# GpSimd negates the high parts of the weight pairs from the first forget slab on, with another slot table and order, in a hybrid RG-LRU and HGRN2 block

### What does this kernel compute?

```python
u = rmsnorm(x, pre_norm_w)                           # x: 1 x 1024 x 1024
p = einsum('bsd,de->bse', u, w_in)                   # w_in: 1024 x 6144
lru_x, lru_gate, q, f_raw, v, hgrn_gate = split(p, 6)
xc = causal_depthwise_conv(lru_x, conv_w, conv_b)
y_lru = rg_lru(xc, ...) * silu(lru_gate)             # two gate products, a scan over time
f = lb + (1 - lb) * sigmoid(f_raw)
o = hgrn2_chunked(silu(q), 1 - f, v, log(f))         # 8 heads, chunks of 64, a state per head
y_hgrn = rmsnorm(o, gnorm_w) * silu(hgrn_gate)
out = x + rmsnorm(concat(y_lru, y_hgrn) @ w_out, post_norm_w)
```

### What does the change do?

From the first forget pair on, GpSimd itself writes -hi into lo, in two halves of 128x1024, and ScalarE does it for the pairs and gates before. The slot table from the fifteenth pair on is another one, and the tiles of w_out and their order follow it. The third gate group comes before the second forget slab, the second pair of value tiles is computed by halves of the contraction, so that the first half's pair is released in the middle, and around the fifth slab the transpose of the gate comes before that of the keys. On ScalarE the copy of the keys of head 3 comes after the logarithm of head 4.

```diff
 SLOT = [0, 1, 2, 3, 0, 1, 2, 3, 0, 1,
-        0, 1, 2, 3, 0, 1, 2, 0, 1, 3,
-        0, 1, 2, 3]
+        0, 1, 2, 3, 1, 2, 0, 1, 2, 3,
+        1, 2, 0, 3]
...
+BY_POOL = ENTRY["F", 0]
...
             if name == "V":
-                return (first_half_done, 1) if j == 2 else (prod_done, JOB["V", 4 * (j // 2) + 3] + 1)
+                return (prod_done, JOB["V", 2 * j + 1] + 1) if j % 2 else (first_half_done, j // 2 + 1)
...
-                for i, nj in ((1, ("q", 10)), (0, ("q", 11)), (3, ("V", 2)), (2, ("V", 3))):
+                for i, nj in ((3, ("q", 10)), (0, ("q", 11)), (2, ("V", 2)), (1, ("V", 3))):
...
                 def low_part(e):
-                    pool.wait_ge(minus_high, e - RAW + 1)
-                    to = gwl if name == "G" else lo[SLOT[PAIR[name, j]]]
+                    to, high_to = (gwl, gwh) if name == "G" else (lo[SLOT[PAIR[name, j]]], hi[SLOT[PAIR[name, j]]])
+                    if e < BY_POOL:
+                        pool.wait_ge(minus_high, e - RAW + 1)
+                    else:
+                        pool.wait_ge(*landed(e, False))
+                        for half in range(2):
+                            negated[0] += 1
+                            TS(to[:, half], high_to[:, half], -1.0, None, ALU.mult).then_inc(pool_minus_high, 1)
+                        pool.wait_ge(pool_minus_high, negated[0])
                     pool.dma_start(to[:], source(e), accum_op=ALU.add).then_inc(landed(e, True)[0], 16)
...
                 high("q", 5)
                 high("F", 1)
+                low("q", 5)
                 pool.wait_ge(own_scanned, KD)
...
-                low("q", 5)
                 low("F", 1)
                 high("q", 6)
                 high("q", 7)
-                high("F", 2)
                 low("q", 6)
                 low("q", 7)
+                high("F", 2)
                 low("F", 2)
...
-                    if last:
-                        minus_part("F", 0)
...
-                    elif last:
-                        minus_part("q", 4)
...
-                minus_part("q", 5)
-                minus_part("F", 1)
                 for h in range(NH):
                     table(SIGMOID)
-                    if h:
+                    if h and h != 4:
                         keys_by_token(h - 1)
...
+                    elif h == 4:
+                        keys_by_token(3)
                     hist_decay(h)
-                    if h == 1:
-                        minus_part("q", 6)
-                        minus_part("q", 7)
-                        minus_part("F", 2)
...
-                high_out(1)
-                high_out(3)
-                act.wait_ge(state_done, NH)
-                high_out(2)
+                high_out(3)
+                high_out(2)
+                act.wait_ge(state_done, NH)
+                high_out(1)
...
                     forget(h)
+                    if h == 4:
+
+                        dve.wait_ge(gate_transposed, 2)
+                        TT(chunks(HGG), chunks(mix[0]), par[:, GN].unsqueeze(2).to_broadcast([P, NH, P]),
+                           ALU.mult).then_inc(hgrn_gate_ready, 1)
                     if 2 <= h < 6:
                         state(h - 2)
...
-                    if h == 4:
-
-                        dve.wait_ge(gate_transposed, 2)
-                        TT(chunks(HGG), chunks(mix[0]), par[:, GN].unsqueeze(2).to_broadcast([P, NH, P]),
-                           ALU.mult).then_inc(hgrn_gate_ready, 1)
-                    if h == 1:
+                    if h == 0:
                         gate_group(2)
...
-                values(2)
-                values(3)
+                for half in range(2):
+                    value_tile(2, 0, [half])
+                    value_tile(2, 1, [half])
+                    value_tile(3, 0, [half])
+                    ins = value_tile(3, 1, [half])
+                    if half == 0:
+                        ins.then_inc(first_half_done, 1)
                 slab("F", 0)
                 transposed(GT[0], (gate_silu_ready, 1), (factor_squared, KD))
+                gate_group(2)
                 slab("F", 1)
                 keys_t(0, (queries_ready, 1))
-                gate_group(2)
                 slab("F", 2)
...
                 slab("F", 4)
-                keys_t(3, (keys_by_token_ready, 3))
+                transposed(GT[1], (gate_silu_ready, 2), (keys_by_token_ready, 3))
                 state(2, st0, (state_read, 2))
-                transposed(GT[1], (gate_silu_ready, 2), (keys_by_token_ready, 4))
+                keys_t(3, (hgrn_gate_ready, 1))
                 gate_group(4)
                 slab("F", 5)
-                keys_t(4, (hgrn_gate_ready, 1))
+                keys_t(4, (keys_by_token_ready, 4))
```

More of the change, by code:

```diff
@@ L138, in build @@
         o2h, o2l = sb("o2h", [P, T], F32R), sb("o2l", [P, T], F32R)
-        WOh = {1: sb("WOh1", [P, 4, D], F32R)}
+        WOh = {2: sb("WOh2", [P, 4, D], F32R)}
         G, YH, OT, XO = sb("G", [P, T]), sb("YH", [P, T]), sb("OT", [P, D]), sb("XO", [P, D])
@@ L183, in build @@
         sb("keep_K", [P, T])
-        WOh[2] = sb("WOh2", [P, 4, D], F32R)
+        WOh[1] = sb("WOh1", [P, 4, D], F32R)
         sb("keep_KEt", [P, (before_QO - 4 * T - 16 * D) // 4])
@@ L237, in build @@
         half_high, half_low = sems("half_high half_low")
-        minus_high, prod_done = sems("minus_high prod_done")
+        minus_high, pool_minus_high, prod_done = sems("minus_high pool_minus_high prod_done")
         x_scaled, tap0_ready, taps_added = sems("x_scaled tap0_ready taps_added")
@@ L383, in _ @@
                 n = [0]
-                TT = pool.tensor_tensor
+                TT, TS = pool.tensor_tensor, pool.tensor_scalar
+                negated = [0]
                 def step(ins):
@@ L427, in _ @@
                 pool_tmp = [der[:, TMP + i] for i in range(8)]
-                TS = pool.tensor_scalar
                 def series(ks):
@@ L762, in _ @@
                         A(QO[:], mix[0][:], ACT.Copy).then_inc(queries_ready, 1)
+                    elif h == 4:
+                        keys_by_token(3)
                     hist_decay(h)
-                    if h == 1:
-                        minus_part("q", 6)
-                        minus_part("q", 7)
-                        minus_part("F", 2)
[L768 to L780, removed]
+                assert negated[0] == BY_POOL
                 def exps(n):
@@ L1224, in low_out @@
                 def low_out(n, half):
-                    i = (1, 3, 2)[n]
+                    i = (3, 2, 1)[n]
                     dve.wait_ge(wout_high, n + 1)
@@ L1509, in mean_squares @@
                     M(mix[1][:, t], ones1[:], o2s[:, t], start=True, stop=True).then_inc(mean_squares_done, 1)
-                WO_AT = {0: 0, 1: 1, 2: 3, 3: 2}
+                WO_AT = {0: 0, 1: 3, 2: 2, 3: 1}
                 def out_part(m, cs):
@@ L1588 @@
     wo = np.ascontiguousarray(np.asarray(w_out)[0].reshape(4, 4, P, D).transpose(0, 2, 1, 3))
-    wo = np.ascontiguousarray(wo[[0, 1, 3, 2]])
+    wo = np.ascontiguousarray(wo[[0, 3, 2, 1]])
     post_w = np.ascontiguousarray(np.asarray(post_norm_w))
```

### Where does the old version spend its time?

One profiled execution on the slowest core, in us unless ns is written; L12 is line 12 of the kernel. 1 busy time (PEld: TensorE's weight loads), 2 busy tenths in 40 slices (PEclk: granted clock), 3 DMA queues, 4 the chain that ended last, 5 costly groups with the idle time before them and its releaser, 6 DMA issues.

```text
span 416.8 us, 4656 instructions; the slowest of 8 cores (414.7 to 416.8 us)
## 1 busy us (share of the span) xinstructions
PE 405.4 (97%) x1910; PEld 335.0 (80%) x1910; DVE 230.1 (55%) x243; ACT 246.6 (59%) x229; POOL 56.3 (14%) x99
## 2 busy tenths in 40 slices
PE   8999999999999999999999989989999999999994
PEld 7887888888888888888888768878888888888673
DVE  2797986495696239457145141542515639364762
ACT  4694679556995387792467827474576317206611
POOL 0003680020020101002401112012000100000000
PEclk9999999999999999999999999999999999999998
DMA  7974929558259467525798996867935318726201
GB/s 207 322 233 156 191 52 227 133 102 300 58 87 215 148 151 168 127 58 109 208 189 242 220 260 163 226 112 216 246 83 151 66 36 253 252 103 205 98 0 50
DMA packets 11109, 66.94 MB, mean 161 GB/s; under 512 B 1616, under 2 KB 1616, under 8 KB 4944
## 3 DMA queue, kind: packets, MB, share of 16 engines
q0 software_dynamic: 7488, 50.33, 50.4%
q1 hardware_dynamic: 3456, 16.30, 12.4%
q10 hardware_dynamic: 144, 0.00, 0.0%
HBM read 66.11 MB, written 0.52 MB: 160 GB/s over the span
## 4 chain that ended last, share of the span: by engine, by line
PE 88%; DMA 9%; ACT 1%; issue 1%; DVE 0%; DVEq 0%; SPq 0%; ACTq 0%
PE prod L1328 29%; PE prod L1340 21%; PE mix L1389 10%; PE mix L1340 7%; PE prod L1275 6%; DMA hi<-pairs 5%; PE prod L1521 4%; DMA lo<-pairs 3%; PE mix L1328 3%; PE prod L1516 2%; PE prod L1414 2%; PE mix L1427 1%; DMA R<-xT 1%; PE mix L1405 1%; PE mix L1398 1%
## 5 line engine op out<-in xcount | busy, mean ns | idle before, releaser
L1328 PE MATMUL prod<-xh,hi 128*128 128x512 f32 x208 | 81.3, 391 | 0.0
L1328 PE MATMUL prod<-xh,lo 128*128 128x512 f32 x208 | 81.0, 389 | 0.0
L1328 PE MATMUL prod<-xl,hi 128*128 128x512 f32 x208 | 80.9, 389 | 0.0
L562 ACT ACTIVATE lo<-hi 128x2048 fp32r<-128x2048 f32 x22 | 41.8, 1908 | 43.6 <-DMA hi<-pairs 43.6
L1340 PE MATMUL prod<-hi,xh 128*128 128x512 f32 x128 | 50.5, 394 | 0.0
L1340 PE MATMUL prod<-lo,xh 128*128 128x512 f32 x128 | 49.9, 390 | 0.0
L1340 PE MATMUL prod<-hi,xl 128*128 128x512 f32 x128 | 49.8, 389 | 0.0
L1328 PEld LDWEIGHTS prod<-xh,lo 128*128 128x128 f32 x208 | 39.0, 188 | 8.2
L1328 PEld LDWEIGHTS prod<-xh,hi 128*128 128x128 f32 x208 | 39.1, 188 | 8.0
L1328 PEld LDWEIGHTS prod<-xl,hi 128*128 128x128 f32 x208 | 39.1, 188 | 8.0
L419 POOL DMA_DIRECT2D lo<-pairs x22 | 19.0, 881 | 130.5 <-ACT lo L562 130.5
(11 more groups left out here) (236 smaller groups left out, 727.7 us busy)
## 6 DMA issues: line engine op xcount, KB each, us to landing
hi<-pairs POOLq DMA_DIRECT2D x22, 1024.0 KB, 8.1
lo<-pairs POOLq DMA_DIRECT2D x22, 1024.0 KB, 9.7
WO<-w_out SPq DMA_DIRECT2D x4, 2048.0 KB, 10.7
gwh<-gates POOLq DMA_DIRECT2D x4, 512.0 KB, 8.5
gwl<-gates POOLq DMA_DIRECT2D x4, 512.0 KB, 6.1
raw<-pairs SPq DMA_DIRECT2D x3, 512.0 KB, 16.3
XC<-xT SPq DMA_DIRECT2D x3, 512.0 KB, 13.0
I<-xT SPq DMA_DIRECT2D x2, 512.0 KB, 8.6
```

Source lines behind the costliest of these rows:

```text
L562: A(lo[i][:], hi[i][:], ACT.Copy, scale=-1.0).then_inc(minus_high, 1)
L1328: ins = M(product(g)[:, half * HALF:(half + 1) * HALF], w[:, i % 2, k], u[:, half, k], start=(first and k == 0), stop=(last and k == KD - 1))
```

### How long did it take before?

| | |
|---|---|
| time, median of 3 runs | 420.02 us (419.76 to 420.17) |
| the profiled execution's own time | 418.54 us |
| its span, slowest core (core 5) | 416.8 us |
| spans of the eight cores | 414.7 to 416.8 us |
| TensorE busy | 405.4 us, 97% of the span |
| VectorE busy | 230.1 us, 55% |
| ScalarE busy | 246.6 us, 59% |
| GpSimd busy | 56.3 us, 14% |
| ScalarE writes -hi into lo, 22 times | 41.8 us, 1908 ns each |
| GpSimd's waits for ScalarE's lo before a low DMA | 130.5 us |
| chain that ended last | TensorE 88%, DMA 9%, ScalarE 1% |

### Faster or slower?

Run time went up by 8.5%.

The changed kernel takes 456.2 us (median of four executions) against 420.0 us: ratio 1.0847, 95% interval 1.0809 to 1.0884. One of the four, at 487.2 us, fell in a slower state of the chip and is not in the ratio; the median of the other three is 455.7 us. The profiled execution took 454.2 us; its span is 452.5 us, 35.7 us more than before.

What follows compares the result with a forecast made beforehand. The prediction took TensorE to bound the kernel, with 4.2 us open from 215 to 290 us: 420.0 - 4.2 for waits removed + 1.5 for two new waits = 417.3 us, range 415.6 to 420.0.

Steps and rivals of the forecast that it cites:

- what GpSimd pays: GpSimd's write of -hi into lo in two halves: about 2.6 us a pair, covered by its idle engine.
- ScalarE would no longer stop before the transpose: Between 215 and 290 us, TensorE's 1.5 us wait before a transpose, for ScalarE's copy of keys, goes.
- the 2.7 us of waits for low parts: TensorE's waits for low parts of gate columns, 215 to 290 us; slots freed about 10 us sooner should end them.
- the one before gate group 2: New TensorE wait of about 0.5 us at about 208 us, for gate group 2's second low part.
- The one after the fifth slab: New TensorE wait, about 1.0 us, for VectorE's scaling and gate multiply, after a transpose and state product of some 1.7 us.
- From 290 us on TensorE has no hole, so the gain should reach the end: TensorE stays busy from 290 us to the end, so time saved earlier should shorten the whole kernel.
- The strongest way to end slower: GpSimd's negation at several times the write's price, each low part 3 or 4 us later: about 423 us; slower overall 0.09.

### Why was the prediction wrong?

The forecast was 417.3 us, in a range of 415.6 to 420.0; the kernel took 456.2 us. The main cause is that GpSimd's negation, two writes of about 3.0 us a pair where ScalarE needs 1.9 us, stands in line with that engine's own DMA issues. Put into the kernel before with nothing else changed, it took the time from 420.0 to 448.4 us. A second cause is an order of DMA issues, one high part behind two low parts: moved ahead alone, it brought the changed kernel from 456.2 to 445.5 us. With ScalarE negating, the changed slots and orders took 433.3 us, and 419.1 us once that high part was issued ahead and two of ScalarE's negations came earlier. The two causes overlap: their 28.3 and 10.7 us add up to more than the 36.2 us of the loss.

Point by point:

- The step that failed is the one on what GpSimd pays: 2.6 us a pair, and nothing of it in the sum, as "its own engine is idle and this is covered". Neither held. GpSimd was 14% busy, but it is the engine that issues every high and low DMA in order, and its idle time was waiting: in the kernel before, from 190 us on, 67.3 us for ScalarE's lo and 49.9 us for TensorE to free a slot. While it negates it issues nothing. With the second half of every pair negated twice the kernel took 492.3 us, with only the first half negated 428.9 us: +36.1 and -27.4 us, for the twelve pairs from 196 us on 3.0 and 2.3 us each, for a write of about 2.8 us. An engine whose idle time can be filled does not show such a slope.
- The price, 2.6 us a pair, was sized by a memset of as many elements (1.28 us), an operation that reads nothing. The negation reads and rounds, and took 2.76 us at the least for each half, 5.5 to 7 us a pair. This is the larger part of the error: with a negation of 2.8 us a pair, by leaving out a half, the kernel took 428.9 us, so 27.4 of the 36.2 us go with the price. That is still 8.9 us above the kernel before and above the range. How much of the 8.9 us is the negation at the forecast's price, and how much the order of the issues, stays open, as no run has both half the negation and the high part moved ahead.
- The forecast has no term for an issue that the diff moves: the high part of the third forget pair goes behind the low parts of two q pairs. It had gone out at 224.8 us and now went at 239.1 us, though its slot was free at about 224.8 us here too. Moving it back was worth 10.7 us.
- The Trainium skill, GPSIMD Engine Reference, section "Engine selection", says that an elementwise operation of one input runs on GpSimd at roughly line rate. By the 128 float32 a cycle of the same page, section "Performance versus the Vector engine", and the 1.2 GHz of the Trainium skill's page "Trainium Architecture — The Big Picture", section "The five engines, in one table", 1024 elements a partition would be an estimate of 0.85 us. The trace does not agree: 2.76 us, and the measurement decides. The Trainium skill's GPSIMD Engine Reference, section "Elementwise — side-by-side cycle accounting", has 2.6 cycles an element for two inputs, an estimate of 2.2 us; that is nearer, though the negation has one input.
- That ScalarE would no longer stop before the transpose, 1.5 us, was right: no such wait is in the changed kernel's list.
- That earlier slots would end the 2.7 us of waits for low parts was wrong. In the changed kernel those waits are 30.4 us. And even with ScalarE negating and the two orders mended they are 3.2 us. There GpSimd stood 10.3 us until the third forget pair's slot was free, issued its high part at 227.0 us and both low parts of the next gate group right behind it, and the later of these landed 17 us after its issue, at 245.05 us; the DMA engines were busy 95% from 240 to 265 us. The low parts were thus issued only 1 and 4 us earlier than in the kernel before (227.5 and 228.1 us against 228.5 and 232.4), and three transfers met.
- Of the two new waits the one before gate group 2 was right: 0.45 us measured, 0.5 forecast. The one after the fifth slab was oversized: 1.0 us forecast, 0.1 us in the run with ScalarE negating and the two orders mended, as the transpose and the state product took 0.87 and 1.56 us there, 2.4 us together where the forecast had 1.7.
- "From 290 us on TensorE has no hole, so the gain should reach the end" held only while supply kept up: the kernel before has no hole from 290 to 390 us, the changed one has. The longest wait, 18.0 us, is at 333 to 351 us, before the value products.
- The strongest way to end slower was named rightly in kind, GpSimd's negation at a multiple of the write's price, and sized at 423 us, as each low part was taken to be late by itself. The delays add, since the next high part is issued behind the negations: nine of them, 53.4 us together, lie in one chain of 127.5 us, and the same nine pairs took 88.5 us before. Nor was it VectorE's work that made the price: with VectorE idle a half takes 2.76 us already.
- The clock was in no term. TensorE's granted clock was 1.00 to 240 us, and then 0.79 in 240 to 256 us, 0.74 in 280 to 300 us and 0.63 in 333 to 356 us, the stretches in which it stood waiting, with 1.00 between them. Its work took 8.4 us more than before; that the lower clock accounts for it fits the rows below and was not tested by itself.

Windows of the changed kernel around the end of that wait, columns as before (us, TensorE busy, weight load, VectorE, ScalarE, GpSimd, clock, DMA share, GB/s):

```profile
342.00:352.00 10.00, 0.49 (x1) 0.50 (x2) 2.85 (x2) 0.00 (x0) 1.93 (x3) 0.50 0.68 157
352.00:354.00 2.00, 2.00 (x6) 1.54 (x5) 0.00 (x0) 0.00 (x0) 0.05 (x1) 0.50 0.66 262
354.00:356.00 2.00, 2.00 (x8) 1.59 (x8) 0.00 (x0) 0.00 (x0) 2.00 (x1) 0.77 0.00 0
356.00:364.00 8.00, 8.00 (x37) 6.63 (x36) 0.00 (x0) 0.00 (x0) 5.33 (x4) 1.00 0.27 33
```

After 18.0 us without work the granted clock is at its lower level, 0.50 or 1.2 GHz, when work comes back at 351.5 us, and at the upper one, 1.00 or 2.4 GHz, in the window from 356 us. The 48 matmuls that follow the wait take 12.75 us in the chain, the next 48 take 10.93 us. So the wait cost its 18.0 us and then 1.8 us more.

### What carries over to other kernels?

An engine that issues DMAs is not idle because its busy share is low: look at what it waits for and whether its next issue stands behind that wait, and until a run shows otherwise charge the work put there to the supply of data. Issue the loads of free buffers before the work on loaded ones. Take the price of an operation from one that reads and writes the same kinds of operands, not from a memset.

### What did the runs show of the hardware?

GpSimd's tensor_scalar on 128x1024, float32 in and float32r out, took 2.76 us at the least and 3.97 at the most, 2.95 in the median of 28. The least is its price with VectorE idle: VectorE had no instruction while the last pair was negated. The longest started 0.6 us after a scan of VectorE, which took its usual 2.02 us. Both, with what VectorE did next, and then the last pair:

```profile
338.48 3.97 POOL L427 TENSOR_SCALAR lo<-hi 128x1024 fp32r<-128x1024 f32 x1
...
337.87 2.02 DVE L977 TENSOR_TENSOR_SCAN SB<-ones,LF 128x896 f32<-128x896 f32 x1 [3.89 <-issue]
339.80 0.99 DVE L986 TENSOR_SCALAR KO<-K,der 128x128 f32<-128x128 f32 x1
340.72 0.73 DVE L987 TENSOR_SCALAR K<-K,der 128x896 f32<-128x896 f32 x1
...
353.95 5.51 POOL L427 TENSOR_SCALAR lo<-hi 128x1024 fp32r<-128x1024 f32 x2 [9.73 <-DMA hi<-pairs]
```

VectorE paid as well. The groups of VectorE's scaling of 128x128, from the list by line: in the kernel before, then in the changed one.

```profile
L997 DVE TENSOR_SCALAR KO<-K,der 128x128 f32<-128x128 f32 x8 | 2.6, 323 | 0.0
```

```profile
L986 DVE TENSOR_SCALAR KO<-K,der 128x128 f32<-128x128 f32 x8 | 5.7, 717 | 0.0
```

The Trainium skill, SBUF — State Buffer, section "Who interferes with whom", says that VectorE and GpSimd share one pair of ports as an exclusive lock, which VectorE wants in its two-port modes and, against a GpSimd instruction that reads, with two inputs in SBUF; whoever issues first has it for the whole instruction. These rows agree in part. The two engines lengthen one another, and the 3.97 us are 1.2 us more than the least, where 1.4 us of the scan were left. But VectorE's scaling of 128x128 at 339.80 us began while that write ran, to 342.45 us, and took 0.99 us in place of 0.32, not the 2.65 us that were left of the write; the scaling of 128x896 right behind it took its usual 0.73 us inside the same write.

How much of the 36 us this is can be bounded only for GpSimd's side: the 28 writes took 6.2 us more in all than 28 times their least time (83.5 - 28 x 2.76). What VectorE's longer instructions cost stays open.
